# PEER's second products: the low products of a slab ahead of its joint products

### Which function is being tuned?

```
def one_block(xi):                                   # PEER: 16384 experts, 8 heads, 16 picks each
    q = (xi @ w_query).reshape(B, T, PEER_HEADS, 2, PEER_HALF)
    ...
    gate = jax.nn.softmax(best, axis=-1)
    u = u_tab[idx]
    h = jax.nn.gelu(jnp.einsum('bthkd,btd->bthk', u, xi).astype(jnp.float32), approximate=False)
    w = (gate * h).astype(xi.dtype)
    return jnp.einsum('bthk,bthkd->btd', w, v_tab[idx])
```

### What was edited?

For the slabs 1 to 126 of each PEER layer the eight low products come first, behind a wait for the high half of `middle` and for `lo`; then the waits for the low half of `middle` and for `hi`, and the eight joint products. The first slab, which opens the banks, keeps its order under the name `opening`; the last slab keeps its own function. The counter `eaten` is raised by the last joint product instead of the last low product.

```diff
                 def high(v, c):
 
                     cols = hi[:, (v0 + v) % RING, c * P:(c + 1) * P]
-                    pe.matmul(k.bank[V_BANK[c]][:, 0:2 * TD], cols, middle[:, v % 2].rearrange("p s t -> p (s t)"),
-                              start=(v == 0), stop=False, skip_group_check=True)
+                    return pe.matmul(k.bank[V_BANK[c]][:, 0:2 * TD], cols,
+                                     middle[:, v % 2].rearrange("p s t -> p (s t)"),
+                                     start=(v == 0), stop=False, skip_group_check=True)
...
+                def opening():
+
+                    pe.wait_ge(m_lo.sem, m_lo.at(1))
+                    pe.wait_ge(k.hi_done, v0 + 1)
+                    for part in (range(0, 5), range(5, KD)):
+                        for c in part:
+                            if V_BANK[c] < 3:
+                                pe.wait_ge(gated.sem, gated_before(NK - 1 - (NK - 1 - V_BANK[c]) % 3))
+                            high(0, c)
+                        pe.wait_ge(*k.lo_at[v0])
+                        for c in part:
+                            last = low(0, c)
+                    last.then_inc(k.eaten, 1)
+
                 def second(v):
 
+                    pe.wait_ge(m_hi.sem, m_hi.at(v + 1))
+                    pe.wait_ge(*k.lo_at[v0 + v])
+                    for c in range(KD):
+                        low(v, c)
                     pe.wait_ge(m_lo.sem, m_lo.at(v + 1))
                     pe.wait_ge(k.hi_done, v0 + v + 1)
-                    for part in (range(0, 5), range(5, KD)) if v == 0 else (range(KD),):
-                        for c in part:
-                            if v == 0 and V_BANK[c] < 3:
-                                pe.wait_ge(gated.sem, gated_before(NK - 1 - (NK - 1 - V_BANK[c]) % 3))
-                            high(v, c)
-                        pe.wait_ge(*k.lo_at[v0 + v])
-                        for c in part:
-                            last = low(v, c)
+                    for c in range(KD):
+                        last = high(v, c)
                     last.then_inc(k.eaten, 1)
...
-                for v in range(NK - 1):
+                opening()
+                for v in range(1, NK - 1):
                     second(v)
                 last_second()
```

### What did one profiled run look like?

One profiled execution on the slowest core, in us unless ns is written; L12 is line 12 of the kernel. 1 busy time (PEld: TensorE's weight loads), 2 busy tenths in 40 slices (PEclk: granted clock), 3 DMA queues, 4 the chain that ended last, 5 costly groups with the idle time before them and its releaser, 6 DMA issues. The chain is left out here.

```text
span 2096.6 us, 37782 instructions
## 1 busy us (share of the span) xinstructions
PE 2047.1 (98%) x13979; PEld 1892.5 (90%) x13979; DVE 1622.0 (77%) x3108; ACT 1229.3 (59%) x2579; POOL 1065.6 (51%) x604
## 2 busy tenths in 40 slices
PE   9899999999999999999999999999999999999999
PEld 8789998888999999877998888899999988997888
DVE  7658986677699998666698677769999878557776
ACT  6555577777555555644456777755555555555443
POOL 2217977777577771011697777756777315000000
PEclk9999999999999999999999999999999999999999
DMA  5145665555799998553565555569999856335554
GB/s 171 57 155 168 203 196 182 181 181 182 252 354 352 360 363 272 155 161 122 166 199 178 187 180 189 183 211 345 365 358 364 310 172 219 102 120 172 192 191 151
DMA packets 151095, 451.78 MB, mean 215 GB/s; under 512 B 20720, under 2 KB 25584, under 8 KB 150912
## 3 DMA queue, kind: packets, MB, share of 16 engines
q1 hardware_dynamic: 127936, 381.64, 54.6%
q0 software_dynamic: 22688, 67.72, 8.8%
q10 hardware_dynamic: 288, 0.01, 0.0%
HBM read 439.14 MB, written 9.44 MB: 214 GB/s over the span
## 5 line engine op out<-in xcount | busy, mean ns | idle before, releaser
L250 ACT ACTIVATE hi<-raw 128x1024 fp32r<-128x1024 f32 (+2 forms) x705 | 737.8, 1047 | 384.1 <-PE bank L1499 103.0
L259 POOL TENSOR_TENSOR lo<-raw,hi 128x1024 fp32r<-128x1024 f32 x256 | 619.0, 2429 | 198.1 <-ACT hi L250 196.2
L259 DVE TENSOR_TENSOR lo<-raw,hi 128x1024 fp32r<-128x1024 f32 (+2 forms) x449 | 543.2, 1213 | 178.5 <-ACT hi L250 177.3
L1534 PE MATMUL bank<-pe_middle,hi 128*128 128x384 f32 x2048 | 415.5, 344 | 11.0 <-DVE pe_middle L1848 10.3
L1534 PEld LDWEIGHTS bank<-pe_middle,hi 128*128 128x128 f32 x2048 | 348.1, 189 | 19.7 <-DVE pe_middle L1848 19.1
L1488 PE MATMUL bank<-xx,hi 128*128 128x512 f32 x1176 | 302.3, 396 | 0.0
L1499 PEld LDWEIGHTS bank<-xx,lo 128*128 128x128 f32 x2048 | 270.4, 189 | 13.6
L1499 PE MATMUL bank<-xx,lo 128*128 128x256 f32 x2048 | 281.4, 280 | 0.0
L1539 PE MATMUL bank<-pe_middle,lo 128*128 128x192 f32 x2048 | 266.8, 271 | 0.0
L1539 PEld LDWEIGHTS bank<-pe_middle,lo 128*128 128x128 f32 x2048 | 265.7, 191 | 0.0
L1615 POOL DMA_INDIRECT pe_seen<-pe_aside,pe_picks x128 | 203.2, 1587 | 117.9 <-DVE pe_sums_aside L1861 59.3
(11 more groups left out here) (431 smaller groups left out, 3403.1 us busy)
## 6 DMA issues: line engine op xcount, KB each, us to landing
raw<-in_peer_u SPq DMA_DIRECT2D x256, 512.0 KB, 3.5
raw<-in_peer_v SPq DMA_DIRECT2D x256, 512.0 KB, 5.8
raw<-in_w_gate_up SPq DMA_DIRECT2D x44, 512.0 KB, 4.1
raw<-in_w_in SPq DMA_DIRECT2D x34, 512.0 KB, 4.4
raw<-in_gla_w_in SPq DMA_DIRECT2D x24, 512.0 KB, 4.5
raw<-in_w_down SPq DMA_DIRECT2D x22, 512.0 KB, 3.6
raw<-in_w_query SPq DMA_DIRECT2D x16, 512.0 KB, 3.5
pe_aside<-pe_stage SPq DMA_DIRECT2D x32, 256.0 KB, 4.3
```

Of the source, the lines that this page charges most:

```text
L250: act.activation(k.hi[:, n % RING, at_hi:at_hi + x * e], k.raw[:, n % RAW, 0:x * e], ACT.Copy).then_inc(k.hi_done, 1)
L259: eng.tensor_tensor(k.lo[:, n % RING, at_lo:at_lo + x * e], k.raw[:, n % RAW, 0:x * e], k.hi[:, n % RING, at_hi:at_hi + x * e].bitcast(F32 ...
L1534: pe.matmul(k.bank[V_BANK[c]][:, 0:2 * TD], cols, middle[:, v % 2].rearrange("p s t -> p (s t)"), start=(v == 0), stop=False, skip_group_c ...
```

### How long did it take before?

| | |
|---|---|
| measured time | 2096.22 us (median of 3) |
| span of the profiled execution | 2096.6 us |
| PE (TensorE matmul) busy | 2047.1 us (98%) |
| PEld (weight load) busy | 1892.5 us (90%) |
| DVE (VectorE) busy | 1622.0 us (77%) |
| ACT (ScalarE) busy | 1229.3 us (59%) |
| POOL (GpSimd) busy | 1065.6 us (51%) |
| HBM traffic | 214 GB/s over the span |

### What did the forecast say?

The prediction took TensorE as nearly always busy in the second products, losing 10.3 us to waits for VectorE's low half; counting about 6.7 us of it, 2096.2 - 6.7 = 2089.5 us, range 2085 to 2095.

### What happened to the run time?

The kernel now needs 0.68% less time.

The changed kernel takes 2082.72 us (median of 4 runs, 2077.47 to 2085.78) against 2096.64 us for the kernel before (median of 4 runs, one more than in its table): ratio 0.9932, 95% interval 0.9914 to 0.9951. That is 13.9 us faster, with an interval of 10.3 to 18.0 us. The profiled execution, whose span of 2075.7 us is shown here, was the quickest of the four, so its trace can show somewhat more than the gain between medians.

A forecast was written before the change was run, and what follows sets the result against it.

The forecast's parts named there:

- The mechanism: Second products of both PEER layers: 0.87 us of low products cover nearly all of each wait, at most 1.0 us.
- the upper bound is thus 10.3 us: TensorE's waits at slab starts for the low half of `middle`: 10.3 us in 33 waits, taken as the most gainable.
- 6.7 us forecast: Gain counted for the second products, below the 10.3 us bound: 2096.2 - 6.7 = 2089.5 us.
- The discount for the DMA engines: VectorE and DMA must run some 2% faster, DMA share already 0.97; part of the 10.3 us may return as slab waits.
- The strongest way to the other side: Extra wait holds matmul queue 50 ns in each of 252 slabs, DMA limit returns stalls: 2108.8 us; slower 0.04.

The follow-up runs named there:

- short mixes: Kernel before with all mixes but each layer's first cut to 64 of 1024 columns, gathers whole: 2081.60 us, ratio 0.9925.
- short gathers: Kernel before with mixes and gathers both cut to 64 columns, all but each layer's first: 2086.41 us, ratio 0.9949.

### Why was the prediction wrong in size?

The main cause of the gain: a slab of 128 rows of the value table has eight joint products, which need both halves of the activations, and eight low products, which need the high half alone. In the kernel before, TensorE stood at the start of many slabs waiting for the low half of the activations, which VectorE delivers late because it adds up a gathered row (a mix) first. The changed kernel does the slab's low products during this wait. The measured gain is 13.9 us (2096.64 to 2082.72 us, ratio 0.9932, interval 0.9914 to 0.9951). With the low products first but the wait for the low half put back ahead of them, the kernel took 2097.74 us, ratio 1.0004 (0.9990 to 1.0019): the order alone gives nothing that shows.

- **The mechanism was right.** The prediction said that what the low products need never comes later than the low half, and that 0.87 us of low products cover nearly all of a wait of at most 1.0 us. After the change TensorE shows no wait ahead of the low products, and its row for the low half fell from 10.3 us in 33 waits to 3.1 us in 9. That a mix stands ahead of the low half was right too: with the mixes left out of the kernel before, TensorE was busy for 50.00 of 50 us from 650 to 700 us, and the kernel took 2075.42 us. The prediction did not see how little room VectorE has: it takes 2.80 us for a slab with a mix and 1.40 us for one without, and while the mixes last the kernel places one in 16 of 25 slabs. By these numbers it needs 2.30 us a slab on average, as long as TensorE's own 2.30 us. So VectorE can hardly make up for lateness, and the 0.87 us of low products is room that it lacked.

- **The step that failed was "the upper bound is thus 10.3 us".** The prediction took the idle time that the profile shows ahead of the joint products for all that the wait costs. By the starts of the products the two stages lost 23.3 us above 2.30 us a slab before the change and 6.4 us after it (in the quickest of its four executions): 16.9 us won, against 6.7 us forecast and 13.9 us measured between medians. Only 9.1 of the 10.3 us lie within these slabs; the rest is ahead of each layer's first. The idle row is too small because the matmuls overlap: a low product is shown as 273 ns long while the next starts after 0.11 us, so TensorE looks busy for some 0.16 us into each wait, and the slower restart (1.68 instead of 1.59 us for eight joint products) is in no idle row. One wait shown as 0.21 us cost 0.38 us at its own slab and 0.09 us at the next.

- **The rows at hand held the right size.** From 650 to 700 us the profile of the kernel before counts 332 products; at 16 a slab that is 2.41 us, while an undisturbed slab takes 2.30 us. Over 127 slabs in two layers 0.11 us a slab would be 28 us; with the next 50 us, of 338 products, it is 2.39 us a slab and 22 us. The two stages lost 23.3 us. The weight loads' wait for the same half was 19.1 us before and 5.6 us after, a difference of 13.5 us, where the matmul rows showed 7.2 us. The Trainium skill (Perfetto Trace Analysis, section Identifying the Most-Contended Engine) says that the busy share of matmuls is not a good measure of how close TensorE is to its peak, because matmuls are pipelined, and names the share of peak FLOPs and the busy share of weight loads instead. The trace agrees: from 650 to 700 us the products rose by 4.8% (332 to 348), the busy time of weight loads by 4.2% (47.86 to 49.88 us) and that of matmuls by only 2.3% (48.88 to 50.00 us).

- **The discount for the DMA engines.** The prediction took 3.6 us off because VectorE and the DMA engines would have to run faster. The tightening is there: the DMA share from 650 to 700 us rose from 0.97 to 0.99, and ScalarE's wait for value slabs rose from 8.1 to 32.6 us. But the low products cover most of the lateness that this brings too, since only 6.4 us of slab time are lost in all. Some of that stands behind late slabs: a stall of 0.46 us at 624.49 us comes behind a mix that followed waits of ScalarE for slabs of 1.53 and 0.58 us. How much in all was not separated.

- **The strongest way to the other side**, an added wait that would hold the matmul queue for 50 ns in each slab, did not show: slabs in which nothing is late start 2.30 us apart in both kernels (605.43, 607.73, 610.03 after the change).

- **What stays open:** in the kernel before, how many of the 23.3 us begin with the length of the mix and how many with a late slab. The mixes account for all but 3.9 us, since without them only each layer's first slab and its merge (VectorE's two closing additions of the finished rows) stalled; but leaving the mixes out also left out their gathers' traffic, and with it late slabs.

### What carries over to other kernels?

When a step has two groups of products and one needs an operand that comes later, put the other group first: the wait then hides behind work that is due anyway, and the other order by itself cost nothing that shows here (ratio 1.0004). Size a wait of TensorE by the starts of its products (products in a stretch, or the period of a repeated step, against the undisturbed period), not by the idle time shown: here 10.3 us were shown where 23.3 us were lost.

### What did the runs show of the hardware that was not expected?

Gathers that bring 256 B of each row instead of 4 KB landed sooner after their issue, and VectorE still waited longer for them. With short mixes in the kernel before, a gather took 7.7 us from issue to landing whole and 4.9 us short (medians), but VectorE's waits rose from 17.0 us in 20 to 24.9 us in 15, though the DMA share from 600 to 650 us had fallen from 0.98 to 0.73. What had grown is the issue: GpSimd's two issuing instructions for a mix took 1.62 and 1.54 us instead of 1.51 and 1.44 us. With 0.30 us ahead of each that is by estimate 3.76 us for a mix, where one is due every 3.59 us (16 in 25 slabs of 2.30 us). Why they grew stayed open. The kernel took 2086.41 us (ratio 0.9949, 0.9934 to 0.9964) with short gathers and 2081.60 us (ratio 0.9925, 0.9897 to 0.9953) with whole ones; the intervals overlap, so this difference in time is not sure.

A wait that is already met cost TensorE nothing that the starts show: with one more wait in each of 252 slabs, slabs in which nothing is late start 2.30 us apart, as before. A wait that is not met costs more than its length: the first eight products behind it took 1.68 instead of 1.59 us.
